# Gate and up projections as seven block products, with sums and products of the blocks on GpSimd

## The edit

For each pair of 128-channel groups p (11 of them) and each pair of token blocks x (three quads of 512, 384 and 180 columns on even cores, of 512, 256 and 204 on odd ones), gate (g = 0) and up (g = 1) are each a 2x2 block product: two halves of 512 input channels by two channel groups, times two halves of input by two token blocks. Seven products of four matmuls each replace eight. Sums of weight blocks (S1 to S4) and of token blocks (T1 to T4) are made on GpSimd in bf16. ScalarE copies the first product to SBUF, and VectorE adds the banks to it in five sums for each of gate and up. Of the four gate-by-up multiplications of a quad, VectorE keeps the one labelled 11 and GpSimd does the other three, except in the first six quads, where VectorE does all four. Weights come as one slab for a channel pair, three slots deep, and the down projection runs in two passes over the output's halves.

```diff
-        sp[f"fg{j}"] = [("fm", "w_g", 0, 8, j * 512, w, 0)]
-        sp[f"fu{j}"] = [("fm", "w_u", 0, 8, j * 512, w, 0)]
+    for p in range(11):
+        sp[f"fp{p}"] = [("fm", "w_g", 0, 8, p * 256, 256, 0), ("fm", "w_u", 0, 8, p * 256, 256, 2048)]
     for n in range(2):
         for k in range(3):
...
-             + [x for j in range(6) for x in (f"fg{j}", f"fu{j}")]
-             + [f"fd{n}{k}" for k in range(3) for n in range(2)])
...
+        self.QUADS = [(0, 0), (0, 1), (1, 0), (1, 1), (0, 2), (1, 2)] + [(p, x) for p in range(2, 11) for x in range(3)]
...
+        for part, bufs in ((self.QUADS[0:6], self.tX), (self.QUADS[6:], self.tY)):
+            free = list(range(8))
+            for p, x in part:
+                got = {}
+                for nm, g in (("s1", 0), ("s1", 1), ("u2", 0), ("u2", 1), ("t15", 0), ("t15", 1), ("g11", 0)):
+                    got[nm, g] = k = free.pop(0)
+                    shared = bufs is self.tX or k >= 5
+                    self.tmap[p, x, nm, g] = (bufs, k, last.get((bufs is self.tX, k)) or (last.get((True, k)) if shared else None))
+                for w, nm in (("11", "g11"), ("22", "t15"), ("12", "u2"), ("21", "s1")):
+                    for g in (0, 1) if w != "11" else (0,):
+                        free.append(got[nm, g])
...
+    LHS = {1: "A11", 2: "A12", 3: "S4", 4: "A22", 5: "S1", 6: "S2", 7: "S3"}
+    RHS = {1: "11", 2: "21", 3: "22", 4: "T4", 5: "T1", 6: "T2", 7: "T3"}
+    BANK = {1: "a", 2: "a", 6: "b", 7: "b", 4: "b", 5: "c", 3: "c"}
+    def wq(self, p, g, nm):
+        if nm in ("S1", "S2", "S4"):
+            return self.Sq[p % 2][g][nm]
+        o = 2048 * g + 512 * {"A11": 0, "A12": 1, "A21": 2, "S3": 2, "A22": 3}[nm]
+        return self.mem["ring"][self.slot[f"fp{p}"]][:, o:o + 512]
+    def hq(self, x, nm):
+        return self.Tq[x][nm] if nm[0] == "T" else self.Bq[x][nm]
...
+    def pdone(self, E, p, x, g):
+        E.wait_ge(self.full(("b", p, x, g)), ("P", p, x, g, 4))
+    def pool_T(self, E, x, k):
+        B, T = self.Bq[x], self.Tq[x]
+        if k == 1:
+            self.h2_wait(E, x)
+            self.tfree(E, x)
+            E.e.tensor_tensor(out=T["T1"], in0=B["12"], in1=B["11"], op=ALU.subtract).then_inc(self.s("tsum").up((x, 1)), 1)
+        elif k == 3:
+            E.wait_ge(self.s("tsum"), (x, 1))
+            E.e.tensor_tensor(out=T["T3"], in0=B["22"], in1=B["12"], op=ALU.subtract).then_inc(self.s("tsum").up((x, 3)), 1)
+        elif k == 2:
+            E.wait_ge(self.s("tsum"), (x, 1))
+            E.e.tensor_tensor(out=T["T2"], in0=B["22"], in1=T["T1"], op=ALU.subtract).then_inc(self.s("tsum").up((x, 2)), 1)
...
+    def pool_S(self, E, p, g, k):
+        A = lambda nm: self.wq(p, g, nm)
+        if k == 1:
...
+            E.e.tensor_tensor(out=A("S1"), in0=A("A21"), in1=A("A22"), op=ALU.add).then_inc(self.s("ssum").up((p, g, 1)), 1)
+        elif k == 2:
+            E.wait_ge(self.s("ssum"), (p, g, 1))
+            E.e.tensor_tensor(out=A("S2"), in0=A("S1"), in1=A("A11"), op=ALU.subtract).then_inc(self.s("ssum").up((p, g, 2)), 1)
+        elif k == 3:
+            E.wait_ge(self.s("ssum"), (p, g, 1))
+            E.e.tensor_tensor(out=A("S3"), in0=A("A11"), in1=A("A21"), op=ALU.subtract).then_inc(self.s("ssum").up((p, g, 3)), 1)
...
+            E.wait_ge(self.s("ssum"), (p, g, 2))
+            E.e.tensor_tensor(out=A("S4"), in0=A("A12"), in1=A("S2"), op=ALU.subtract).then_inc(self.s("ssum").up((p, g, 4)), 1)
...
+    def pe_P(self, E, p, x, g, r, k=None):
+        key, n = (self.BANK[r], p, x, g), self.PQ[x][2]
+        lhs, rhs = self.wq(p, g, self.LHS[r]), self.hq(x, self.RHS[r])
+        first = r in (1, 6, 5)
+        E.wait_ge(self.s(f"w{self.slot[f'fp{p}']}_{g}"), f"fp{p}")
+        self.h2_wait(E, x)
+        if r in (3, 5, 6, 7):
+            E.wait_ge(self.s("ssum"), (p, g, {3: 4, 5: 1, 6: 2, 7: 3}[r]))
+        if r in (4, 5, 6, 7):
+            E.wait_ge(self.s("tsum"), (x, {4: 4, 5: 1, 6: 2, 7: 3}[r]))
+        if r == 2:
+            E.wait_ge(self.s("fs1"), (p, x, g))
+        elif r == 7:
+            E.wait_ge(self.s("fu2"), (p, x, g))
+        elif r == 3:
+            E.wait_ge(self.s("ft15"), (p, x, g))
+        elif r == 4:
+            E.wait_ge(self.s("fc22"), (p, x, g))
+        if first:
+            self.claim(E, key, k)
+        v = self.ps(key)[:, 0:n]
+        for c in range(4):
+            i = E.e.matmul(v, lhsT=lhs[:, c * 128:(c + 1) * 128], rhs=rhs[:, c, :], start=(first and c == 0), stop=(c == 3),
+                           skip_group_check=True)
+        i.then_inc(self.full(key).up(("P", p, x, g, r)), 1)
...
+    def act_s1(self, E, p, x, g):
+        key, n = ("a", p, x, g), self.PQ[x][2]
+        self.temp_wait(E, p, x, "s1", g)
+        E.wait_ge(self.full(key), ("P", p, x, g, 1))
+        E.e.activation(out=self.temp(p, x, "s1", g), in_=self.ps(key)[:, 0:n], func=AF.Copy).then_inc(self.s("fs1").up((p, x, g)), 1)
...
+    def dve_sum(self, E, p, x, g, nm):
+        r, bank, arg, out, done = {"u2": (6, "b", "s1", "u2", "fu2"), "t15": (5, "c", "s1", "t15", "ft15"),
+                                   "22": (7, "b", "t15", "t15", "fc22"), "12": (3, "c", "u2", "u2", "fc12"),
+                                   "21": (4, "b", "s1", "s1", "fc21")}[nm]
+        key, n = (bank, p, x, g), self.PQ[x][2]
+        if nm in ("u2", "t15"):
+            self.temp_wait(E, p, x, nm, g)
+        E.wait_ge(self.s("fs1"), (p, x, g))
+        if nm == "22":
+            E.wait_ge(self.s("ft15"), (p, x, g))
+        elif nm in ("12", "21"):
+            E.wait_ge(self.s("fu2"), (p, x, g))
+            E.wait_ge(self.s("ft15"), (p, x, g))
+        E.wait_ge(self.full(key), ("P", p, x, g, r))
+        i = E.e.tensor_tensor(out=self.temp(p, x, out, g), in0=self.ps(key)[:, 0:n], in1=self.temp(p, x, arg, g), op=ALU.add)
+        if nm in ("12", "21"):
+            i.then_inc(self.evac(key).h, 1)
+        else:
+            i.then_inc(self.s(done).up((p, x, g)), 1)
+    FROM = {"11": ("g11", "a", 2), "12": ("u2", "c", 3), "22": ("t15", "b", 7), "21": ("s1", "b", 4)}
...
+    def act_silu(self, E, p, x, w):
+        nm, bank, r = self.FROM[w]
+        v, n = self.temp(p, x, nm, 0), self.PQ[x][2]
+        if w == "11":
+            key = ("a", p, x, 0)
+            self.temp_wait(E, p, x, "g11", 0)
+            E.wait_ge(self.full(key), ("P", p, x, 0, 2))
+            i = E.e.activation(out=v, in_=self.ps(key)[:, 0:n], func=AF.Silu)
+            i.then_inc(self.evac(key).h, 1)
+        else:
+            self.c_wait(E, p, x, 0, w)
+            E.e.activation(out=v, in_=v, func=AF.Silu).then_inc(self.s("fsil").up((p, x, w)), 1)
...
+    def pool_mul(self, E, p, x, w):
+        self.dve_mul(E, p, x, w)
+    def dve_mul(self, E, p, x, w):
+        nm, n = self.FROM[w][0], self.PQ[x][2]
+        if p == 4 and self.ZI[p, x] == self.ZI[4, 0]:
...
+            E.wait_ge(self.s("fsil"), (p, x, w))
+            self.c_wait(E, p, x, 1, w)
+            u = self.temp(p, x, nm, 1)
+        i = E.e.tensor_tensor(out=self.act_of[p, x, w], in0=g, in1=u, op=ALU.mult)
+        if w == "11":
+            i.then_inc(self.evac(uk).h, 1)
+        else:
+            i.then_inc(self.s("fm" if self.ZI[p, x] < 6 else "fmp").up((p, x, w)), 1)
...
+    def pe_tail(self, E):
+        for z, (p, x) in enumerate(self.QUADS):
+            if z < 6:
+                continue
+            for r, i in ((1, 0), (6, 2), (5, 4), (2, None), (7, None), (3, None), (4, None)):
+                for g in range(2):
+                    self.pe_P(E, p, x, g, r, None if i is None else (6 * z + i + g) % 8)
+        k = 0
+        for hf in range(2):
+            for n in range(self.NT):
+                for q in range(len(self.cols(n, hf))):
+                    self.pe_down(E, n, hf, q, k % 8)
+                    k += 1
...
+    def act_tail(self, E):
+        late = None
+        for p, x in self.QUADS[6:]:
+            self.act_s1(E, p, x, 0)
+            if late is not None:
+                self.act_silu(E, *late, "21")
+            self.act_s1(E, p, x, 1)
+            self.act_silu(E, p, x, "11")
+            self.act_silu(E, p, x, "22")
+            self.act_silu(E, p, x, "12")
+            late = p, x
+        self.act_silu(E, *late, "21")
...
+    def dve_tail(self, E):
+        for p, x in self.QUADS[6:]:
+            for g in range(2):
+                self.dve_sum(E, p, x, g, "u2")
+            for g in range(2):
+                self.dve_sum(E, p, x, g, "t15")
+            self.dve_mul(E, p, x, "11")
+            for g in range(2):
+                self.dve_sum(E, p, x, g, "22")
+            self.dve_sum(E, p, x, 0, "12")
+            self.dve_sum(E, p, x, 1, "12")
+            for g in range(2):
+                self.dve_sum(E, p, x, g, "21")
...
+        for g in range(2):
+            for k in (1, 2, 3, 4):
+                self.pool_S(E, 0, g, k)
+        for k in (1, 2, 3, 4):
+            self.pool_T(E, 0, k)
+        key = ("GA", lb, 1, 3, 0)
```

(233 more changed lines are left out.)

1058 lines of the change are left out of this document (602 added, 456 removed).

## The computation

```python
D_MODEL, BATCH, SEQ, D_FF = 1024, 4, 4096, 2816

def swiglu(h, w_gate, w_up, w_down):
    return (jax.nn.silu(h @ w_gate) * (h @ w_up)) @ w_down

h = rmsnorm(x, norm_mix_g[l])
proj = h @ w_in[l]
...                                          # two mixers, y_a and y_b
merged = jax.nn.sigmoid(gate_a) * y_a + jax.nn.sigmoid(gate_b) * y_b
x = x + merged @ w_out[l]
h2 = rmsnorm(x, norm_ffn_g[l])
x = x + swiglu(h2, w_ffn_gate[l], w_ffn_up[l], w_ffn_down[l])
return rmsnorm(x, norm_final_g)
```

## The kernel as it stood

| quantity | before |
|---|---|
| median of 3 runs | 1019.03 us (1014.62 to 1020.08) |
| the profiled execution's own time | 1012.84 us |
| its span on the slowest core (spans of all: 996.2 to 1011.3) | 1011.3 us |
| TensorE matmul busy | 963.8 us (95%) |
| VectorE busy | 443.2 us (44%) |
| ScalarE busy | 385.7 us (38%) |
| GpSimd busy | 24.0 us (2%) |
| TensorE in the chain that ended last | 89% |

### Profiler output for the unedited kernel

One profiled execution on the slowest core, in us unless ns is written; L12 is line 12 of the kernel. 1 busy time (PEld: TensorE's weight loads), 2 busy tenths in 40 slices (PEclk: granted clock), 3 DMA queues, 4 the chain that ended last, 5 costly groups with the idle time before them and its releaser, 6 DMA issues.

```text
span 1011.3 us, 15369 instructions; the slowest of 8 cores (996.2 to 1011.3 us)
## 1 busy us (share of the span) xinstructions
PE 963.8 (95%) x5426; PEld 516.5 (51%) x5426; DVE 443.2 (44%) x702; ACT 385.7 (38%) x688; POOL 24.0 (2%) x49
## 2 busy tenths in 40 slices
PE   1899999999999999999989999999999999999997
PEld 0345555554556554455545646455554654444455
DVE  3568576676868743666624212122221221222223
ACT  2544476849678632455514111111111111111112
POOL 1000000000000000000000000000000000000000
PEclk9999999999999999999999999999999999999999
DMA  7970607000004453566696030204013062233212
GB/s 146 268 149 1 126 1 126 1 1 1 2 1 78 90 132 77 151 183 183 155 170 132 9 75 1 43 1 83 1 22 63 1 167 84 93 116 110 82 55 79
DMA packets 33298, 82.38 MB, mean 81 GB/s; under 512 B 16960, under 2 KB 16960, under 8 KB 30016
## 3 DMA queue, kind: packets, MB, share of 16 engines
q0 software_dynamic: 5904, 33.03, 18.1%
q1 hardware_dynamic: 27177, 48.05, 15.7%
q10 hardware_dynamic: 135, 0.25, 0.1%
HBM read 93.05 MB, written 17.63 MB: 109 GB/s over the span
## 4 chain that ended last, share of the span: by engine, by line
PE 89%; DMA 5%; ACT 2%; issue 2%; DVE 1%; SPq 1%; DVEq 0%; ACTq 0%; POOLq 0%
PE pf L422 57%; PE pf L1326 16%; PE pf L430 5%; PE pf L1155 5%; PE pf L728 3%; DMA ring<-xall 2%; DMA hT_sb<-rtmp_sb 2%; DMA ring<-wall 1%; SPq L4336 0%; PE pf L1007 0%; PE pf L336 0%; PE pf L1060 0%; PE pf L1009 0%; PE pf L939 0%; PE pf L964 0%
## 5 line engine op out<-in xcount | busy, mean ns | idle before, releaser
L422 PE MATMUL pf<-hT_sb,ring 128*128 128x512 bf16 (+2 forms) x3040 | 576.8, 346 | 4.7 <-DVE hT_sb L344 2.4
L422 PEld LDWEIGHTS pf<-hT_sb,ring 128*128 128x128 bf16 x3040 | 296.2, 98 | 257.5 <-issue 9.7
L1326 PE MATMUL pf<-ring,arena_sb 128*128 128x512 bf16 (+2 forms) x728 | 158.6, 373 | 1.9 <-DVE hT_sb L1335 1.9
L1326 PEld LDWEIGHTS pf<-ring,arena_sb 128*128 128x128 bf16 (+1 forms) x728 | 75.1, 105 | 80.1 <-issue 2.8
L1291 DVE TENSOR_TENSOR arena_sb<-rtmp_sb,pf 128x512 bf16<-128x512 f32 (+2 forms) x52 | 31.4, 603 | 113.4 <-PE pf L422 111.5
L1282 ACT ACTIVATE rtmp_sb<-pf 128x512 f32<-128x512 f32 (+2 forms) x56 | 29.6, 528 | 127.1 <-PE pf L422 127.1
L1335 DVE TENSOR_TENSOR hT_sb<-pf,hT_sb 128x512 f32<-128x512 f32 (+2 forms) x35 | 23.7, 676 | 116.9 <-PE pf L1326 116.9
L422 PE MATMUL pf<-arena_sb,ring 128*128 128x512 bf16 (+2 forms) x320 | 70.8, 345 | 1.0 <-DVE U_sb L996 0.9
L1341 ACT ACTIVATE rtmp_sb<-hT_sb 128x1024 bf16<-128x1024 f32 (+1 forms) x16 | 16.9, 1057 | 127.0 <-DVE hT_sb L1335 127.0
L430 PE MATMUL pf<-ring,hT_sb 128*128 128x512 bf16 (+1 forms) x272 | 63.1, 379 | 0.0
L1155 PE MATMUL pf<-ring,arena_sb 128*128 128x512 bf16 (+1 forms) x248 | 59.6, 383 | 0.0
(11 more groups left out here) (147 smaller groups left out, 810.4 us busy)
## 6 DMA issues: line engine op xcount, KB each, us to landing
ring<-wall POOLq DMA_DIRECT2D x25, 1024.0 KB, 11.6
ring<-xall SPq DMA_DIRECT2D x14, 512.0 KB, 9.5
arena_sb<-xall SPq DMA_DIRECT2D x14, 512.0 KB, 4.8
x1spill<-arena_sb SPq DMA_DIRECT2D x14, 512.0 KB, 3.2
hT_sb<-x1spill SPq DMA_DIRECT2D x14, 512.0 KB, 3.3
out<-hT_sb SPq DMA_DIRECT2D x14, 512.0 KB, 2.7
ring<-wall POOLq DMA_DIRECT2D x6, 512.0 KB, 6.9
ring<-wall POOLq DMA_DIRECT2D x8, 256.0 KB, 9.6
```

The source lines that it names most:

```text
L422: i = E.e.matmul(v, lhsT=ring[:, o:o + 128], rhs=rhs[:, c, :], start=(c == 0), stop=(c == kc - 1))
L1326: ins = E.e.matmul(self.ps(key)[0:CH, 0:w], lhsT=self.actv[c, b][:, o:o + CH], rhs=ring[:, z:z + w], start=(c == 0), stop=(c == 21))
```

## Measured

Change in run time: -1.5%.

The changed kernel took 1003.34 us (median of 4 runs, 1000.48 to 1005.44) against 1018.87 us: a ratio of 0.985 with a 95% interval of 0.982 to 0.989. That is 15.5 us or 1.5% less: clear of the noise, but short of the 2% from which a change counts as faster here, and of the 40 us that the matmuls taken away were reckoned at on an even core. On the even cores alone the gain is smaller still: in the two profiled executions their spans have medians of 1009.4 and 998.7 us, 10.7 us apart. In the changed kernel the even cores end last.

What follows compares the result with a forecast made beforehand. TensorE was taken to bound the changed stage. From 36 us saved, 14 to 20 were to be lost (narrow quads 9, slab about 7, token sums a few), a net gain of some 20: 997 us, range 980 to 1020.

Steps and rivals of the forecast that it cites:

- the 40 us that the matmuls taken away were reckoned at: Gate and up, even core: seven products for eight cut 319 us of matmuls to 279, 40 us less.
- TensorE sets the pace and columns are time: Gate and up: TensorE busy throughout, so removed columns come off the end; 0.42 ns a column, narrow quads too.
- The engines have room: Per channel pair, against some 25 us of TensorE: VectorE's added work 16 us, GpSimd's about 17 us; both fit.
- About 1 us a pair for narrow quads, 9 us in all: Narrow quads: eviction chains as long as matmuls, GpSimd's weight sums before buffer-freeing multiplications; about 1 us per pair, 9 us.
- 7 us for the fourth pair's weights: First load of the fourth channel pair's slab: GpSimd waits its 11.6 us landing, a quad's multiplications behind it; about 7 us.
- Token sums around the first quads: a few us more: Around the first quads of gate and up: GpSimd's token sums cost a few us more.
- 997 us: Whole kernel: the likeliest forecast time, range 980 to 1020 us.
- 14 to 20: Gate and up: the total loss in us set against the 36 saved, for a net gain of some 20.
- the 36 us of matmuls that an odd core saves: Gate and up, odd core: matmul time saved by seven products for eight, 36 us, from which the losses were taken.
- Faster: Whole kernel: the outcome that the change makes it faster, given a chance of 0.76.
- same: Whole kernel: the outcome that its time counts as unchanged, given a chance of 0.10.

## Looking back

### Why the prediction was right, and where it was off

The main cause of the measured outcome: seven products for eight do save 37 us of TensorE time on the even cores (a channel pair takes 25.70 us, where two channel groups took 29.1), and the sums that GpSimd makes, most of them where the mixers hand over to gate and up, give about 25 us of it back. From the kernel before to the changed one, the even cores' spans went from 1009.4 to 998.7 us. With both kinds of sums cut to 16 columns and all else kept, they came to 973.5 us, 36 us under the kernel before, and the kernel took 977.3 us instead of 1003.3.

- **TensorE sets the pace and columns are time: right.** A later channel pair takes 25.70 us on an even core with TensorE busy all of it, where two channel groups took 29.1 us. The 180-column matmuls run at the rate of the wide ones, 0.62 us for eight.
- **The engines have room: right.** VectorE was estimated at 16 us a pair and measured 16.8, GpSimd at 17 and measured 18.6. The row that GpSimd's estimate was taken from, another operation of 128 columns, gave 2.27 ns a column; weight sums of 512 columns take 1.17 us, 2.29 ns a column. The Trainium skill, page "GPSIMD Engine Reference", section 3.1, gives 4497 ns for a two-input add of 2048 float32 columns. This trace agrees: sums of 2048 bf16 columns took 4.06 to 4.50 us.
- **About 1 us a pair for narrow quads, 9 us in all: right size, wrong cores.** Weight sums in front of multiplications cost the odd cores 0.9 us a pair (24.0 us, and 23.12 with either the sums cut short or the multiplications on VectorE). But the even cores end last, 998.7 against 989.6 us, and there a pair runs at its matmuls' pace. This term cost the kernel nothing.
- **7 us for the fourth pair's weights, which GpSimd waits for with multiplications behind it: right mechanism, 3 us in size.** The third pair takes 29.0 us instead of 25.7, and GpSimd stands idle for that load for 3.5 us, not for 11.6. With the multiplications on VectorE it takes 26.5, with the weight sums short 26.0.
- **"Token sums around the first quads: a few us more": the step that failed.** This term had no row behind it. With the token sums cut to 16 columns the even cores' spans were 16.8 us shorter; with the weight sums cut as well, the first two pairs became shorter by another 6 us (77.0 to 70.7), a cost for which the prediction had no term. It counted GpSimd's own time and the order of its work. It did not count what GpSimd's instructions do to VectorE. While a token sum of 4.1 to 4.5 us ran, a VectorE addition of two SBUF tiles took 3.17 us instead of 0.56, and two scalings of an SBUF tile to bf16 took 7.95 instead of 1.42; operations with a PSUM operand stayed as they were. VectorE's list is fixed, so evictions behind such an operation came late, TensorE idled 3.2 us, and ran at its lower clock (granted 0.50) for some 3 us afterwards. With the same sums made in four instructions each, all work kept, the addition took at most 1.46 us, gate and up began 7.5 us earlier, and the kernel took 992.8 us. How the weight sums' part divides into direct waits (4.1 us of TensorE for one of them), lower clock and a hold on VectorE was not measured.
- **The total: near, in part by luck.** 997 us was said and 1003.3 measured. The terms of loss that were listed add up to 16 us and a few more, not to "14 to 20", and 997 goes with the 14. They were set against the 36 us of matmuls that an odd core saves. On the even cores, which end last in the changed kernel, about 37 us were saved and 27 lost, a gain of 10.7. The kernel's time fell by 15.5 all the same, because before the change an odd core mostly ended last, at a granted clock of about 0.98. Two terms too large and one far too small did the rest. "Faster" had a chance of 0.76 and "same" 0.10; with 1.5%, under the 2% between them, the less likely of the two came.

The Trainium skill, page "SBUF — State Buffer", section "Who interferes with whom", describes the path that VectorE and GpSimd share as an exclusive lock, not a shared bandwidth. This case agrees: the held operations ended 0.4 to 0.6 us after the GpSimd instruction ended, and shorter GpSimd instructions made shorter delays. The Trainium skill, page "GPSIMD Engine Reference", section 1, names VectorE instructions with two SBUF inputs, or in a mode that uses two ports, as the ones that contend. The first kind is seen here (3.17 us instead of 0.56); no run here shows which mode the scalings to bf16 ran in.

Still open are the last 7 us of TensorE's waits with both sums cut short (4.4 before the change), and how much of the time at the lower clock would go with shorter waits alone; neither was tried by itself.

### What to carry to other kernels

When work moves to GpSimd, look at what VectorE does in the same microseconds: in this case operations with two SBUF operands (3.17 us for 0.56), and scalings from one SBUF tile to bf16 (7.95 us for two, for 1.42), waited for the GpSimd instruction under way, while those with a PSUM operand (0.54 and 0.68 us) didn't. Keep GpSimd's instructions short where VectorE is on the way to TensorE, and put long ones where VectorE has slack. And judge a change by the stage: here the steady stage kept what was saved, 3.4 us a pair, and the start of it lost more than half of the total. Two variants that keep all the work are at least as good as the changed kernel: token sums in quarters took 992.8 us, and the later multiplications back on VectorE 995.8. The two together were not tried.

### What the runs showed of the hardware that was not expected

GpSimd is held up as well: four sums that took 17.3 us as single instructions took 22.4 us in quarters, some 4 us more than sixteen undisturbed sums of that width at 1.15 us, with VectorE's operations let in between. And the cost of an idle stretch of TensorE is more than the stretch: after 3.23 us of idle time four matmuls of 360 columns took 1.15 us where 0.61 is usual, and the mean granted clock from 500 to 600 us was 0.93 in the changed kernel, 0.97 on the same core with both sums cut short.
